# The differential-attention layer at the end of a two-block transformer kernel: order of scores, matmul units and evictions, and the bank of the query part

**Profiler page.** How to read it: one execution, slowest core, us unless ns; L and a number is a source line. 1 busy time by engine, 2 the same in 40 slices (tenths; PEclk the granted TensorE clock), 3 DMA queues, 4 the chain that set the end, 5 groups by cost and what they waited for, 6 DMA issues and landing times.

```text
span 2667.9 us, 31379 instructions
## 1 busy us (share of the span) xinstructions
PE 2527.2 (95%) x11984; PEld 1972.5 (74%) x11984; DVE 1430.2 (54%) x1900; ACT 1162.6 (44%) x1698; POOL 215.5 (8%) x120
## 2 busy tenths in 40 slices
PE   6999999979999999997999999999799999999988
PEld 5887777747876666686777777788587777777767
DVE  4644545524545454465376676633546374653664
ACT  6544434513454434355456556422424334253442
POOL 0000000000000000001355554000000000000000
PEclk9999999988999999998999999999899999999999
DMA  6556677655577888864233332323234243242323
GB/s 219 182 182 214 224 246 245 215 191 203 182 239 261 288 279 276 285 236 132 79 94 90 94 94 92 110 79 101 81 97 133 80 126 94 87 133 79 118 88 126
DMA packets 275111, 425.07 MB, mean 159 GB/s; under 512 B 14374, under 2 KB 92988, under 8 KB 273852
## 3 DMA queue, kind: packets, MB, share of 16 engines
q1 hardware_dynamic: 273596, 418.09, 48.0%
q10 hardware_dynamic: 1408, 5.51, 0.5%
HBM read 421.45 MB, written 2.10 MB: 159 GB/s over the span
## 4 chain that ended last, share of the span: by engine, by line
PE 89%; DVE 3%; ACT 3%; DMA 2%; issue 1%; SPq 0%; ACTq 0%; DVEq 0%
PE ps L694 63%; PE ps L1038 13%; PE ps L766 3%; PE ps L1045 2%; PE ps L842 1%; ACT ring_hi L1249 1%; PE ps L1130 1%; DMA ring<-in_ev_w_out 1%; PE ps L1148 1%; PE ps L869 1%; DMA ring<-in_od_w_in 1%; PE ps L777 1%; PE ps L742 1%; DVE ring_lo L1671 1%; PE ps L854 1%
## 5 line engine op out<-in xcount | busy, mean ns | idle before, releaser
L1249 ACT CAST ring_hi<-ring 128x1024 fp32r<-128x1024 f32 (+2 forms) x590 | 611.5, 1039 | 1150.2 <-PE ps L694 742.9
L1671 DVE TENSOR_TENSOR ring_lo<-ring,ring_hi 128x1024 fp32r<-128x1024 f32 (+2 forms) x526 | 632.8, 1210 | 798.3 <-ACT ring_hi L1249 795.2
L694 PE MATMUL ps<-ring_hi,act_hi 128*128 128x512 f32 (+2 forms) x1272 | 511.8, 402 | 16.4 <-DVE ring_lo L1671 9.2
L694 PE MATMUL ps<-ring_hi,features_hi 128*128 128x512 f32 x1152 | 463.3, 402 | 35.3 <-DVE features_lo L2080 14.2
L694 PE MATMUL ps<-ring_hi,act_lo 128*128 128x512 f32 (+2 forms) x1272 | 493.6, 388 | 0.0
L694 PE MATMUL ps<-ring_lo,act_hi 128*128 128x512 f32 (+2 forms) x1272 | 492.8, 387 | 0.0
L694 PE MATMUL ps<-ring_hi,features_lo 128*128 128x512 f32 x1152 | 454.2, 394 | 0.0
L694 PE MATMUL ps<-ring_lo,features_hi 128*128 128x512 f32 x1152 | 454.2, 394 | 0.0
L694 PEld LDWEIGHTS ps<-ring_hi,act_hi 128*128 128x128 f32 x1272 | 241.2, 190 | 106.9 <-issue 31.0
L694 PEld LDWEIGHTS ps<-ring_hi,features_hi 128*128 128x128 f32 x1152 | 219.4, 190 | 104.2 <-issue 41.4
L694 PEld LDWEIGHTS ps<-ring_hi,act_lo 128*128 128x128 f32 x1272 | 240.8, 189 | 50.7
(11 more groups left out here) (229 smaller groups left out, 2308.0 us busy)
## 6 DMA issues: line engine op xcount, KB each, us to landing
ring<-in_mod_w SPq DMA_DIRECT2D x192, 512.0 KB, 5.4
ring<-in_att_w_in SPq DMA_DIRECT2D x128, 512.0 KB, 3.6
ring<-in_ev_w_in SPq DMA_DIRECT2D x104, 512.0 KB, 4.5
ring<-in_od_w_in SPq DMA_DIRECT2D x96, 512.0 KB, 5.4
ring<-in_lru_w_in SPq DMA_DIRECT2D x64, 512.0 KB, 4.0
ring<-in_ev_w_out SPq DMA_DIRECT2D x40, 512.0 KB, 3.6
ring<-in_od_w_out SPq DMA_DIRECT2D x36, 512.0 KB, 3.6
ring<-in_lru_w_out SPq DMA_DIRECT2D x32, 512.0 KB, 3.5
```

Of the source, the lines that this page charges most:

```text
L694: mm = pe.matmul(PS[:, bank, 0:n], a, w[:, k - k0, :], start=(k == k_first and j == 0), stop=(k == k_last and j == 2))
L1249: act.copy(high(U, n), raw(U, n)).then_inc(s_hi, 1)
L1671: dve.tensor_tensor(out=low(U, n), in0=raw(U, n), in1=high(U, n).bitcast(F32), op=ALU.subtract).then_inc(s_lo, 1)
```

**Timings so far.**

| what | value |
|---|---|
| median of three runs | 2668.7 us (2667.16 to 2672.61) |
| the profiled execution | 2669.98 us, its span 2667.9 us, mean granted clock 0.976 |
| PE busy | 2527.2 us, 95% of the span |
| DVE, ACT busy | 1430.2 us (54%), 1162.6 us (44%) |
| shares of the chain that ended last | PE 89%, DVE 3%, ACT 3%, DMA 2% |
| first scores of the last layer | at 2034.7 us |
| ACT, high part of a unit (L1249) | 1.04 us |
| DVE, low part of a unit (L1671) | 1.21 us |
| DVE maximum (L2178), ACT exponentials of a step (L1573) | 1.14 us, 1.20 to 1.46 us |
| DVE combination of a step (L2186 and L2187, the longer two of four) | 0.50 us, 0.75 us |
| ACT table load | 1.28 us |
| PE in a step: 12 matmuls, transposes, scores, values | 2.74, 0.44, 1.06, 0.89 us |

**Task.**

```python
def diff_attend(q, k, v, lam):
    s = jnp.einsum("bhcqd,bhckd->bhcqk", q, k).astype(jnp.float32)
    p = jax.nn.softmax(s, axis=-1)
    attn = p[:, :, 0] - lam * p[:, :, 1]
    return jnp.einsum("bhqk,bhkv->bhqv", attn.astype(v.dtype), v)

def diff_attn_mixer(h_lat, h_ctx, w_in, q_g, k_g, lam_vecs, subln_g, w_out, lam_init, cos, sin, need_ctx_out):
    def project(h):
        q, k, v, g = jnp.split(h @ w_in, 4, axis=-1)        # 2048 -> 4 x 2048, 16 heads
        q = rms_norm_2(q.reshape(B_, L, ATT_HEADS, 2, ATT_HEAD_DIM), q_g).transpose(0, 2, 3, 1, 4)
        k = rms_norm_2(k.reshape(B_, L, ATT_HEADS, 2, ATT_HEAD_DIM), k_g).transpose(0, 2, 3, 1, 4)
        return q * (ATT_HEAD_DIM ** -0.5), k, v, g
    ...
    q_l, k_l = apply_axial_rope(q_l, cos, sin), apply_axial_rope(k_l, cos, sin)
    k_all, v_all = jnp.concatenate([k_l, k_c], axis=3), jnp.concatenate([v_l, v_c], axis=2)
    o_l = diff_attend(q_l, k_all, v_all, lam)               # 256 queries, 256 + 256 keys
    # finish: rms norm of each head, times silu(gate), @ w_out; then x + gate * y
```

**Modification.**

- A step's scores are issued before the matmul units and transposes of the step before it, on PE, ACT and DVE; the first scores, maximum and exponentials of a group are issued among the last projection units of the group before it.
- The query part is accumulated in banks 2 and 3 in place of 0 and 1, the key part's tiles go to banks 0 to 3 in order, and units of the value part wait for the heads' banks tile by tile. The output projection's column chunks swap banks (0, 1) and (2, 3).
- The loop over groups is run for two groups, and the third is written out a second time; in that copy the rounding of the attention outputs of earlier groups (y_hi, y_lo) is done among the gate units, and no longer inside the steps of the last group.

```diff
@@ -1086,18 +1086,19 @@
 
                 part, v = divmod(u, 8)
                 hold = None
+                first = isinstance(i, int) and i < 0
                 if part == 0:
-                    tiles = [(2, 0), (3, 1)]
+                    tiles = [(2, 2), (3, 3)]
                     if v == 0:
-                        wait(s_dqe, i * 4 + 4)
+                        wait(s_e2, i * 4 + 4)
                 elif part == 1:
-                    tiles = [(2, 2), (3, 3), (0, 0), (1, 1)]
+                    tiles = [(m, m) for m in range(4)]
                     if v == 0:
-                        hold = {0: (s_dqe, i * 4 + 5)}
+                        hold = {0: (s_re, RES0["att_out"]) if first else (s_dqe, i * 4 + 4), 2: (s_dqe, i * 4 + 5)}
                 elif part == 2:
                     tiles = [(m, 4 + m) for m in range(4)]
-                    if v == 0:
-                        wait(s_oe, i * 8 + 8)
+                    if v == 0 and not first:
+                        hold = {0: (s_e5, i * 8 + 8), 2: (s_e10, i * 8 + 8), 3: (s_oe, i * 8 + 8)}
                 else:
                     tiles = [(2, 0), (3, 1)]
                     if v == 0:
...
@@ -1117,15 +1118,15 @@
                     mm = pe.transpose(PS[:, 3, tt * P:(tt + 1) * P], RQK[:, 4 + tt, j * P:(j + 1) * P], ident)
                 mm.then_inc(s_e1, 1)
 
-            def scores(i, s):
+            def scores(i, s, ahead=0):
 
                 j, tt = divmod(s, 2)
                 if s == 0:
-                    pe.wait_ge(s_dqe, i * 4 + 3)
+                    pe.wait_ge(s_dqe, i * 4 + (4 * ahead + 3))
                 else:
                     pe.wait_ge(s_e5, i * 8 + s)
                 if tt == 0:
-                    pe.wait_ge(s_e2, i * 4 + (j + 1))
+                    pe.wait_ge(s_e2, i * 4 + (4 * ahead + j + 1))
                 for c in range(2):
                     mm = pe.matmul(PS[:, 4 + c, :], DQK[64 * c:64 * c + 64, j, CHUNK + tt * P:CHUNK + (tt + 1) * P],
...
@@ -1168,6 +1169,8 @@
                 for u in range(24, 28):
                     att_unit(i, u)
                 for j in range(4):
+                    if j == 2:
+                        scores(i, 0, 1)
                     att_unit(i, 28 + j)
                     qk_transposes(i, j)
...
@@ -1179,7 +1182,7 @@
                 if u < 4:
                     to_features(tiles_of(XN), 4 + u, 1)
                 if u == 0:
-                    pe.wait_ge(s_re, RES0["att_out"])
+                    pe.wait_ge(s_re, RES0["att_out"] - 1)
                 pe.wait_ge(s_xl, lat + u + 1)
                 att_unit(-1, u)
...
@@ -1190,16 +1193,18 @@
             for u in range(8, 16):
                 att_unit(-1, u)
             projections_behind(-1, False)
-            with pe.Fori(0, GROUPS - 1) as i:
-                scores(i, 0)
+            def heads_behind(i):
                 for s in range(8):
+                    if s < 7:
+                        scores(i, s + 1)
                     att_unit(i, 2 * s)
                     weights_transposes(i, s)
-                    if s < 7:
-                        scores(i, s + 1)
                     att_unit(i, 2 * s + 1)
                     weights_values(i, s)
                 projections_behind(i, True)
+            with pe.Fori(0, GROUPS - 2) as i:
+                heads_behind(i)
+            heads_behind(GROUPS - 2)
 
 
             def att_y(k, m):
@@ -1209,18 +1214,20 @@
                 c, u = OUT_UNITS[j]
                 if c == 0:
                     pe.wait_ge(s_ylo, KT + 2 * u + 2)
-                multiply(UNIT0["att_out"] + j, 2 * u, 2, KT, CHUNK, [(m, 2 * (c % 2) + m) for m in range(TT)], att_y)
+                multiply(UNIT0["att_out"] + j, 2 * u, 2, KT, CHUNK, [(m, 2 * ((c + 1) % 2) + m) for m in range(TT)], att_y)
             last = GROUPS - 1
-            scores(last, 0)
-            pe.wait_ge(s_dqe, 4 * GROUPS)
             pe.wait_ge(s_e2, 4 * GROUPS)
             for s in range(8):
-                out_unit(OUT_FILL[s][0])
-                weights_transposes(last, s)
                 if s < 7:
                     scores(last, s + 1)
-                for j in OUT_FILL[s][1:]:
+                for j in OUT_FILL[s]:
+                    if j == OUT_AHEAD:
+                        pe.wait_ge(s_dqe, 4 * GROUPS)
+                    if j == OUT_FILL[s][-1] and len(OUT_FILL[s]) > 1:
+                        weights_transposes(last, s)
                     out_unit(j)
+                if len(OUT_FILL[s]) == 1:
+                    weights_transposes(last, s)
                 weights_values(last, s)
             for j in range(8, 12):
                 gate_row(j, 4 + j % 2, j - 1 if j >= 10 else 0)
...
@@ -1567,8 +1574,8 @@
                     ins = act.activation(dest[:, m, :], PS[:, bank + m, :], ACT.Silu) if silu else act.copy(dest[:, m, :], PS[:, bank + m, :])
                 ins.then_inc(s_dqe, 1)
 
-            def exponentials(i, s):
-                act.wait_ge(s_e4, i * 8 + (s + 1))
+            def exponentials(i, s, ahead=0):
+                act.wait_ge(s_e4, i * 8 + (8 * ahead + s + 1))
                 for c in range(2):
                     ins = act.activation(DE[:, s % 2, c, :], PS[:, 4 + c, :], ACT.Exp, bias=NM[:, s % 2, c:c + 1],
...
@@ -1594,7 +1601,7 @@
                 act.copy(DQK[:, j, 0:CHUNK], PS[:, 2, :])
                 act.copy(DQK[:, j, CHUNK:CHUNK + SEQ], PS[:, 3, 0:SEQ]).then_inc(s_e2, 1)
 
-            def projections_behind(i, heads):
+            def projections_behind(i, heads, tail=False):
                 take_chunk(i, 1, RQK[:, 0:4, :], 4, 0)
                 att_hi(i, [20])
                 if heads:
@@ -1606,43 +1613,50 @@
                 if heads:
                     outputs_out(i, 2)
                 take_chunk(i, 2, RV, 4, 4)
-                att_hi(i, range(28, 32))
+                for u in range(28, 32):
+                    att_hi(i, [u])
+                    if tail:
+                        y_hi(2 * (u - 28), 2, DYH, DYT)
+                if tail:
+                    act.wait_ge(s_dye, GROUPS - 1)
                 for j in range(4):
                     att_hi(i, [32 + j])
+                    if tail and j < 2:
+                        y_hi(8 + 2 * j, 2, DYH, DYT)
                     qk_out(i, j)
+                    if j == 2:
+                        exponentials(i, 0, 1)
                 take_chunk(i, 3, RG, 2, 0, silu=True)
 
             att_hi(-1, range(4, 8))
             for j in range(4):
                 att_hi(-1, [8 + j])
                 scale_features(mod_scale(3), mod_shift(1, 1), TMP_B, 2 * j, 2)
-            take_chunk(-1, 0, RQK[:, 4:6, :], 2, 0)
+            take_chunk(-1, 0, RQK[:, 4:6, :], 2, 2)
             att_hi(-1, range(12, 20))
             projections_behind(-1, False)
-            with act.Fori(0, GROUPS - 1) as i:
-                exponentials(i, 0)
+            def heads_behind(i, tail=False):
                 for s in range(8):
+                    if s < 7:
+                        exponentials(i, s + 1)
                     att_hi(i, [2 * s + 4])
                     weights_out(i, s)
-                    if s < 7:
-                        exponentials(i, s + 1)
                     att_hi(i, [2 * s + 5])
                     if s == 3:
-                        take_chunk(i, 0, RQK[:, 4:6, :], 2, 0)
-                projections_behind(i, True)
+                        take_chunk(i, 0, RQK[:, 4:6, :], 2, 2)
+                projections_behind(i, True, tail)
+            with act.Fori(0, GROUPS - 2) as i:
+                heads_behind(i)
+            heads_behind(GROUPS - 2, True)
 
             last = GROUPS - 1
-            y_hi(0, 2, DYH, DYT)
-            exponentials(last, 0)
-            y_hi(2, 2, DYH, DYT)
             for s in range(8):
-                his("att_out", [OUT_FILL[s][0] + 4])
-                weights_out(last, s)
                 if s < 7:
                     exponentials(last, s + 1)
-                his("att_out", [j + 4 for j in OUT_FILL[s][1:]])
-                if s < OUT_AHEAD // 2 - 1:
-                    y_hi(4 * s + 4, 4, DYH, DYT)
+                if len(OUT_FILL[s]) > 1:
+                    his("att_out", [OUT_FILL[s][0] + 4])
+                weights_out(last, s)
+                his("att_out", [OUT_FILL[s][-1] + 4])
             for j in range(8, 10):
                 gate_rows_out(G_ATT, j, 4 + j % 2)
             outputs_root(last)
...
@@ -2173,8 +2187,8 @@
                     lo(UNIT0["att_in"] + 32 + u if not isinstance(i, int) else UNIT0["att_in"] + 32 * (i + 1) + u, UNIT,
                        None if isinstance(i, int) else i, 32)
 
-            def maxima(i, s):
-                dve.wait_ge(s_e3, i * 8 + (s + 1))
+            def maxima(i, s, ahead=0):
+                dve.wait_ge(s_e3, i * 8 + (8 * ahead + s + 1))
                 dve.tensor_reduce(NM[:, s % 2, :], PS[:, 4:6, :], AX, ALU.max, negate=True).then_inc(s_e4, 1)
 
             def combine(i, s, link):
...
```

(38 more changed lines are left out.)

**Effect.** About level: a run takes 0.47% less time than it did.

The changed kernel took 2655.18 us (median of 5 runs, 2653.27 to 2659.43) beside 2667.16 us for the kernel before (5 runs): ratio 0.9953, 95% interval 0.9938 to 0.9967, 12.0 us less. The forecast was 2652 us.

What follows compares the result with a forecast made beforehand. TensorE, busy for 95% of the span, was taken to bound the layer. Terms 7.5 + 5 + 5 + 6 - 5 = 18.5 us, taken as 17, gave 2652 us, 8 times in 10 between 2641 and 2664.

Steps and rivals of the forecast that it cites:

- The value part's start: Value part's first unit waits 5.3 us in three waits for the last head's output; starting in long-free banks saves 5 us.
- The start of a group: First query unit at each of three groups: 2.5 us less idle each, 7.5 us, plus some 5 us of slow matmuls.
- The steps with two 12-matmul units: Chain of some 8.2 us plus handovers against PE's 8.1; loses 0.4 us in each of 12 steps, 5 us.
- The last group: Moving the rounding into the gate units and the scores ahead shortens its start by 6 us, with the clock.
- the later steps keep their length: Last group's later steps: a one-unit step still strings together high part, low part, output copy, combination, maximum and exponentials.
- waits not seen: Whole change: the summed gain of 18.5 us is taken as 17 us, for waits the forecast does not see.

**Why the prediction was right, and where it missed.**

The changed kernel took 12.0 us less than the kernel before; 16.7 us had been forecast, from 2668.7 us, the time of the kernel before as it was known then, to 2652 us, with a range of 2641 to 2664 us. The main cause of the measured gain is that two waits of TensorE at each of three groups went: the wait of the value part's first unit for the last head's output, 5.3 us in all, and the wait of the query part's first unit for the gate's banks, 8.0 us in all, with the slow matmuls behind it. In place of the second there are new and shorter waits, 4.8 us in all, none over 0.7 us. In one trace of each kernel the three groups take 12.4 us less, and the last group 0.7 us more. The forecast's terms, one by one:

**The value part's start, 5 us forecast: right.** That change alone, made on the kernel before, took 5.3 us off (2663.2 against 2668.4 us), and no other wait appeared.

**The start of a group, 7.5 us of idle time and 5 us of slow matmuls forecast: right in kind, too large in its first half.** The step that failed is the size of the idle time. The forecast read 4.3 us from the chain between the last transposes and the first query unit; PE ran the first scores in that time, 1.1 us, and the wait itself is 2.65 us, as 8.0 us in three waits say. After the change two waits of 0.6 us stand there and one of 0.3 us behind them. What the starts gained follows from the groups' times: the second group became 3.7 us shorter, of which 1.8 us are the value part's wait, and its steps with two 12-matmul units became 0.6 us longer, so its start gained 2.6 us; in the same way 2.7 and 3.9 us at the first and third group. The sum is 9.2 us where 12.5 were forecast. The slow matmuls were sized well: 4.59 and 5.48 us for twelve that take 2.74, gone in both groups, 4.6 us in all, though at the first start, with a wait as long, there were none to save. 4.6 us are left for the idle time, where 7.5 were forecast, and the waits say the same: 8.0 us for the banks and 1.4 us for the first group's combination before, 4.8 us after.

That both parts of the change are needed was implied, not said, in the forecast, and the runs show it. With the query part's banks alone the kernel took 2675.5 us beside 2668.4, 7.1 us more than before: the first unit's wait fell from 2.7 to 0.3 us and the next transposes waited 3.8 us for a combination that comes no earlier. With the first scores early and the gate's banks shared as before, the first unit waited 14.3 us in three waits, since the gate's copy then stands behind a table load and two exponentials; its three groups took 7.4 us more than those of the kernel before with the value part's change alone.

**The steps with two 12-matmul units, 5 us of loss forecast: right in sign, too large.** The twelve such steps came out 0.6 to 0.8 us longer per group, some 2 us in all: two of them take 16.6 us after (2041.74 to 2058.33) and 16.2 us before (2047.55 to 2063.75). This miss, 2.9 us, and the start's, 3.3 us, nearly cancel.

**The last group, 6 us of gain forecast: this step failed.** It took 104.9 us after the change and 104.3 before. The forecast said that its start shortens by 6 us and that the later steps keep their length. The first half is right: with the last group's steps put back into the old order and all else left as changed, the group took 98.3 us, 6.0 us less than before, and the kernel 2648.65 us. In the kernel before, two output-projection units waited 6.8 us for the low parts of earlier outputs, and these waits are gone. No run parts the moved rounding from the early first scores here, so how the 6 us divide between them is open. The second half is wrong. In the new order a step with one matmul unit runs, one behind the other, high part, low part, output copy, combination, next maximum, next exponentials, and only then the copy of the weights that TensorE's next product waits for. The chain that ended last, kernel after, one such step (start us, us, what):

```profile
2534.82 1.05 ACT ring_hi L1256
...
2537.04 0.28 DVE second_block L2206
2537.32 0.78 DVE second_block L2123 x4
...
2538.93 0.75 DVE second_block L2201
2539.68 1.14 DVE head_stats L2192
...
2541.43 0.86 ACT second_block L1580 x3
2542.29 0.48 ACT second_block L1586
...
2542.82 2.08 PE ps L1149 x8
2544.90 1.60 PE ps L1131 x4
```

From the high part at 2534.82 to the next one in this place at 2552.77 are 17.95 us for two steps; in the kernel before such pairs take 15.1 us (2543.41 to 2558.49). And the product with the values takes 2.08 us where 0.89 is usual. Windows of two steps, kernel after:

```profile
2517.50:2534.80 17.30, 15.32 (x71) 10.79 (x70) 9.28 (x15) 6.89 (x13) 0.00 (x0) 0.90 0.27 91
2534.80:2552.80 18.00, 15.45 (x71) 11.09 (x70) 10.90 (x23) 6.81 (x14) 0.00 (x0) 0.91 0.27 89
2552.80:2568.50 15.70, 13.72 (x70) 10.11 (x70) 9.06 (x15) 6.79 (x14) 0.00 (x0) 1.00 0.28 101
```

Kernel before:

```profile
2543.40:2558.50 15.10, 13.76 (x71) 9.93 (x70) 10.78 (x21) 8.12 (x18) 0.00 (x0) 1.00 0.30 105
```

Each of the three pairs of the changed kernel holds one long wait at the values, 2.0, 2.4 and 2.0 us (waits of PE in the last group, 2515 to 2573 us, kernel after):

```profile
PE ps L1149 <- ACT second_block L1586: 6.4, 3, 2.4
```

At full clock the new order costs 15.7 - 15.1 = 0.6 us for two steps; in the first two pairs the clock fell, and these cost 2.2 and 2.9 us. That the order of the steps does it, and the clock through the order, is shown by the trace of the kernel with the old order in this group: three pairs of 15.1 us, all at full clock, against 17.3, 18.0 and 15.7. In the time of the whole kernel it is less certain: 2648.65 us is 6.5 us below the changed kernel, but with the old order in all four groups the last group took 98.3 us as well, and the kernel 2656.1 us. When ACT's copy alone was moved ahead of the exponentials in the one-unit steps, the longest wait at the values fell from 2.4 to 0.7 us, the clock stayed at 1.00 in these steps and the group took 101.3 us; the median of the kernel, 2657.5 us, does not show this gain. That the clock falls after long single waits fits all this, but it is not settled: of two waits of 2.0 us in the changed kernel, one stood in a stretch at 0.90 and the other in one at 1.00.

The Trainium skill says in "TensorE: Matmul & The Clock Gate", "What's actually happening", that the engine's clock is held at half rate by default and that activity releases it. The trace agrees in kind: of the stretches of 15 to 30 us looked at here, those whose PE waits were all 1.2 us or less stood at 1.00, and those at 0.89 to 0.94 held waits of 2.0 to 3.8 us; but some with such waits stood at 1.00 too: one start of the kernel before (2.7 us), one pair of steps of the changed kernel (2.0 us), and two starts of the kernel with the old order of steps in all groups (2.3 and 2.4 us).

**1.5 us was taken off for waits not seen**; none came beside those told above. Each value part gave 0.3 us that was not forecast, 0.8 us in all: its 192 matmuls take 43.54 us after and 43.81 before.

So the total was near because misses partly cancel: 3.3 us too much at the starts and 6.7 us too much in the last group, against 2.9 us in the steps, 0.3 us at the value part's start and 2.3 us in the last two points. That takes the 17 us of the forecast to 12.5 us in these traces. That the time came out inside the range is in part luck.

**What to carry to other kernels.**

Moving an accumulation to a free bank pays only if the next thing in the list is ready as well: look at what TensorE waits for right behind the wait that is taken away (here the combination, due at nearly the same time), and change both. Issuing a step's scores earlier costs little where the step has enough matmuls to cover maximum, exponentials and combination (some 0.2 us a step with two 12-matmul units; whether it gained anything in these groups stayed open); in a short step it puts the next step's work ahead of the copy that the present step waits for. Before a gap in the chain is counted as idle, look at the timeline for short work that runs inside it.

**What the runs showed of the hardware.**

- A somewhat longer single wait of TensorE cost more than its length. In three pairs of steps with single waits of at most 1.2 us the clock stood at 1.00 and a pair took 15.1 us; with one wait of 2.0 or 2.4 us in each, two of three pairs stood at 0.90 and 0.91 and took 17.3 and 18.0 us. Over the whole last group the same work took 85.8 and 90.7 us, at a granted clock of 0.98 and 0.93.
- The fall is not certain at a given wait: the third pair, with a wait of 2.0 us, stood at 1.00, and with waits of about 2.7 us at three group starts the clock of the kernel before was 1.00, 0.94 and 0.89 in windows of 30 us. The slow stretches are at the lower of the two levels, 1.2 in place of 2.4 GHz: 12 matmuls took 5.48 us where 2.74 is usual.
- A switch between ACT's exponentials and Silu cost 1.28 us and nothing beside it: in the changed kernel the load at 2195.35 us is followed by the exponentials at 2196.64. The Trainium skill gives in "ScalarE: Activation LUTs", "What ACT_TABLE_LOAD costs", 1283 ns for the load and 1380 ns more for a drain; the trace agrees with the first figure and shows no such drain, so the measurement decides.
